# Attention values with the turned weights standing still and 64 value columns moving

## The diff under test

In `values` the turned weights (`pT`, 128 rows of one head) become the stationary operand and 64 value columns of one head the moving one. The product then has tokens on the partitions and the head's 64 columns beside those of the other head. ScalarE copies the two banks to `att_o`, TensorE turns the four 128x128 blocks into bank 7 (`turn_heads`), and ScalarE copies them to `yT` (`heads_out`), counted by the new semaphore `y_out`. Those who waited for the last `att_out` now wait for the last `y_out`.

```diff
+    att_o = hT[:, 0:2, :]
+    y_pair = yT[:].rearrange("p (k c) t -> p k c t", k=2)
...
         def attended(i, past, k, u):
             act.wait_ge(*at("att_pv", at_unit(i, past, u + 2)))
-            act.copy(yT[:, bass.ds(i + (past + 8 * k), 1), :], ps[:, 6 + k, 0:T].unsqueeze(1)).then_inc(sem("att_out"), 1)
+            act.copy(att_o[:, k, :], ps[:, 6 + k, 0:T]).then_inc(sem("att_out"), 1)
+
+        def heads_out(i, past):
+            act.copy(y_pair[:, :, bass.ds(i + past, 1), :], ps[:, 7, :].rearrange("p (k t) -> p k t", k=2).unsqueeze(2)).then_inc(sem("y_out"), 1)
...
                 if u < 2 and past:
                     attended(i, past - 1, u, NU - 2 + u)
+                if u == 2 and past:
+                    heads_out(i, past - 1)
...
-        act.wait_ge(*at("att_out", 17))
+        act.wait_ge(*at("att_turned", at_unit(0, 8, 2)))
+        heads_out(0, 7)
+        act.wait_ge(*at("y_out", 8))
...
-            if u == 3:
-                pe.wait_ge(*at("att_out", i * 2 + (2 * past + 1)))
-            dst = ps[:, 7 if br == "ban" else 6, P * t:P * (t + 1)]
+            if u == 3 and past:
+                pe.wait_ge(*at("y_out", i + past))
             for h in range(2):
-                cols = slice(DK * (1 - h), DK * (1 - h) + P)
+                dst = ps[:, 7 if br == "ban" else 6, P * t + DK * h:P * t + DK * (h + 1)]
...
-                        v, w = hyb["v_cmp"][0:n, g, cols], hyb["pT"][0:n, u % 2, h, :]
+                        v, w = hyb["v_cmp"][0:n, g, DK:2 * DK], hyb["pT"][0:n, u % 2, h, :]
                     else:
-                        v, w = hyb["v"][:, ("slc", "win", "ban").index(br), 2 * k + g, cols], hyb["pT"][:, u % 2, (t + 1) * h + k, :]
-                    ins = pe.matmul(dst, v, w, start=first, stop=(br in ("cmp", "ban") and h == 1 and (br == "cmp" or k == t)))
+                        v, w = hyb["v"][:, ("slc", "win", "ban").index(br), 2 * k + g, DK:2 * DK], hyb["pT"][:, u % 2, (t + 1) * h + k, :]
+                    ins = pe.matmul(dst, w, v, start=first, stop=(br in ("cmp", "ban") and (br == "cmp" or k == t)), skip_group_check=True)
...
+        def turn_heads(i, past):
+            pe.wait_ge(*at("att_out", i * 2 + (2 * past + 3)))
+            for k in range(2):
+                for t in range(NT):
+                    ins = pe.transpose(ps[:, 7, T * k + P * t:T * k + P * (t + 1)], att_o[:, k, P * t:P * (t + 1)], ident)
+            return ins
...
+                if u == 2 and past:
+                    turn_heads(i, past - 1)
                 turn_p(i, past, u, more)
...
-        pe.wait_ge(*at("att_out", 17))
+        turn_heads(0, 7).then_inc(sem("att_turned"), 1)
+        pe.wait_ge(*at("y_out", 8))
```

More of the change, by code:

```diff
@@ L134 @@
                 ("gdn_diff", 1), ("gdn_bg", 1), ("attn_out", 1), ("h_sums", 16), ("act_out", 1 + 11), ("x0_done", 0)),
-    "start_pe": (("bias_rows_ps", 1), ("vec_T", 1), ("mod_sum", 6), ("gate_sum", 4), ("wq_turned", 0)),
+    "start_pe": (("bias_rows_ps", 1), ("vec_T", 1), ("mod_sum", 6), ("gate_sum", 4), ("y_out", 8), ("wq_turned", 0)),
     "late_loads": (("cmp_w_in", 16 * 6), ("wq_in", 0)),
@@ L521, in _ @@
                 q = (step - 4) // 2
-                sp.wait_ge(*at("att_out", 17))
+                sp.wait_ge(*at("y_out", 8))
                 load("wq_in", wq_first[q], w1v["peer_wq_2"][:, KS * WQ_ORDER[q]:KS * (WQ_ORDER[q] + 1), 0:NB])
-        sp.wait_ge(*at("att_out", 17))
+        sp.wait_ge(*at("y_out", 8))
         load("norm_in", ask_gain, a["ffn_norm_2"].partition_broadcast(P))
@@ L2605, in _ @@
         out2_right(1)
-        vec.wait_ge(*at("att_out", 17))
+        vec.wait_ge(*at("y_out", 8))
         out2_left(0, 2, "out2_sums")
```

## What the kernel has to compute

```python
o_cmp = jnp.einsum('bghqc,bcgd->bqghd', p_cmp.astype(dt), vc_c)
...
o_slc = jnp.einsum('bghqk,bgqkd->bqghd', p_s.astype(dt), vs_g)
...
o_win = jnp.einsum('bghql,blgd->bqghd', p_w.astype(dt), vwin)
...
o_a = g[..., 0:1] * o_cmp + g[..., 1:2] * o_slc + g[..., 2:3] * o_win
...
o_b = jnp.einsum('bghql,blgd->bqghd', p_b.astype(dt), vbw)
return jnp.concatenate([o_a.reshape(B, Q_BLOCK, NSA_Q_W),
                        o_b.reshape(B, Q_BLOCK, SWA_Q_W)], axis=-1)
...
out = out.transpose(1, 0, 2, 3).reshape(B, S, MIX_WIDTH)
return out @ w_out
```

## Baseline

| | before |
|---|---|
| median of three runs | 3239.37 us |
| profiled execution, its time | 3237.59 us |
| profiled execution, its span | 3235.9 us |
| TensorE matmul (PE) busy | 2726.6 us, 84% of the span |
| TensorE weight load (PEld) busy | 1619.1 us, 50% |
| VectorE (DVE) busy | 1984.8 us, 61% |
| ScalarE (ACT) busy | 441.4 us, 14% |
| GpSimd (POOL) busy | 925.7 us, 29% |

### Its profile

One profiled execution on the slowest core, in us unless ns is written; L12 is line 12 of the kernel. 1 busy time (PEld: TensorE's weight loads), 2 busy tenths in 40 slices (PEclk: granted clock), 3 DMA queues, 4 the chain that ended last, 5 costly groups with the idle time before them and its releaser, 6 DMA issues.

```text
span 3235.9 us, 26357 instructions
## 1 busy us (share of the span) xinstructions
PE 2726.6 (84%) x9138; PEld 1619.1 (50%) x9138; DVE 1984.8 (61%) x3010; ACT 441.4 (14%) x1071; POOL 925.7 (29%) x713
## 2 busy tenths in 40 slices
PE   5999997989999999999999996878766666666666
PEld 3444665578888884445558474434322222222222
DVE  5655466288766655544027668666666776777655
ACT  1000123121111110002028121000000001000001
POOL 2111200000000000000014026556565666565664
PEclk9999888999999999999999997889878888888888
DMA  9999540457555555555350569999999999999998
GB/s 375 358 398 398 196 134 27 167 191 253 182 168 168 169 169 169 178 172 175 121 178 1 184 231 417 419 419 421 422 421 422 421 416 402 422 421 422 421 421 355
DMA packets 250244, 922.89 MB, mean 285 GB/s; under 512 B 16731, under 2 KB 44579, under 8 KB 183843
## 3 DMA queue, kind: packets, MB, share of 16 engines
q0 software_dynamic: 99840, 637.57, 48.1%
q1 hardware_dynamic: 149893, 283.44, 26.1%
q10 hardware_dynamic: 416, 0.66, 0.1%
HBM read 918.41 MB, written 8.44 MB: 286 GB/s over the span
## 4 chain that ended last, share of the span: by engine, by line
PE 57%; DMA 21%; DVE 11%; POOL 5%; issue 4%; ACT 2%; POOLq 0%; DVEq 0%; ACTq 0%
PE ps L1497 16%; PE ps L1127 11%; DMA arena<-in_peer_v,proj 10%; PE ps L1543 8%; PE ps L1891 6%; DMA proj<-in_peer_v,proj 6%; DMA arena<-in_peer_u,proj 4%; PE ps L1169 3%; POOL proj L626 3%; PE ps L1741 3%; PE ps L1253 1%; DVE arena L2701 1%; POOL arena L626 1%; DVE proj L2701 1%; PE ps L1265 1%
## 5 line engine op out<-in xcount | busy, mean ns | idle before, releaser
L1891 PE MATMUL ps<-arena,gates 128*128 128x512 f32 x516 | 368.1, 879 | 366.3 <-DMA arena<-in_peer_v,proj 252.7
L1891 PE MATMUL ps<-proj,gates 128*128 128x512 f32 x992 | 449.6, 598 | 37.6 <-DMA proj<-in_peer_v,proj 37.5
L1891 PEld LDWEIGHTS ps<-arena,gates 128*128 128x128 f32 x516 | 143.0, 291 | 584.9 <-issue 455.8
L2701 DVE CUSTOM_DVE_ANT_0 proj<-proj,yT 128x2048 f32<-128x2048 f32 x128 | 291.7, 2291 | 229.4 <-DMA proj<-in_peer_u,proj 228.9
L1127 PE MATMUL ps<-ring,hT 128*128 128x512 f32 (+3 forms) x960 | 372.2, 550 | 1.8 <-DVE arena L2412 1.8
L2701 DVE CUSTOM_DVE_ANT_0 arena<-arena,yT 128x2048 f32<-128x2048 f32 x128 | 292.1, 2291 | 119.3 <-DMA arena<-in_peer_u,proj 115.7
L1891 PEld LDWEIGHTS ps<-proj,gates 128*128 128x128 f32 x992 | 184.6, 190 | 288.2 <-issue 287.1
L1127 PEld LDWEIGHTS ps<-ring,hT 128*128 128x128 f32 x960 | 179.3, 191 | 191.3 <-issue 164.4
L626 POOL DMA_INDIRECT arena<-in_peer_u,proj x128 | 200.6, 1567 | 233.8 <-PE ps L1809 119.2
L626 POOL DMA_INDIRECT proj<-in_peer_u,proj x128 | 232.6, 1817 | 97.4 <-DVE proj L2701 54.4
L1497 PE MATMUL ps<-arena,yT 128*128 128x256 f32 x1056 | 242.3, 379 | 0.0
(11 more groups left out here) (500 smaller groups left out, 3740.7 us busy)
## 6 DMA issues: line engine op xcount, KB each, us to landing
arena<-in_w_mod POOLq DMA_DIRECT2D x80, 1024.0 KB, 10.0
ring<-in_ffn_w_gate SPq DMA_DIRECT2D x44, 1024.0 KB, 5.2
ring<-in_ffn_w_up SPq DMA_DIRECT2D x44, 1024.0 KB, 5.2
ring<-in_ffn_w_down SPq DMA_DIRECT2D x88, 512.0 KB, 5.2
ring<-in_w_in SPq DMA_DIRECT2D x40, 1024.0 KB, 8.9
ring<-in_w_out SPq DMA_DIRECT2D x16, 1024.0 KB, 5.4
proj<-in_w_mod POOLq DMA_DIRECT2D x16, 1024.0 KB, 6.0
ring<-in_w_out SPq DMA_DIRECT2D x32, 512.0 KB, 4.6
```

The source lines that it names most:

```text
L1891: ins = pe.matmul(ps[:, 4 * t + b, :], diag[:, j, :], row_slots[n % ROWS][:, NB * b:NB * (b + 1)], start=(h == 0 and j == 0), stop=(h == H ...
L2701: vec.tensor_tensor_reduce(slot, slot, xs[:, g // HEADS], 1.0, 0.0, ALU.mult, ALU.add, peer["h16"][:, 0, r:r + 1]).then_inc(sem(f"free{n % ...
```

## A guess before measuring

TensorE was taken to set the attention stage's pace, busy 13.55 of 14.00 us a head. Added turns of 0.6 us over seven heads (4.2 us) plus 1.5 us at the end gave about +6 us: 3245 us, range 3240 to 3252.

## Timing with the edit

Run time stayed within half a per cent, up by 0.31%.

The changed kernel takes 3248.98 us (median of 8 runs, 3244.86 to 3250.69) against 3238.83 us before (8 runs): a ratio of 1.0031, 95% interval 1.0020 to 1.0042, or 10 us slower. The profiled execution took 3247.6 us with a span of 3245.7 us.

What follows compares the result with a forecast made beforehand.

Steps and rivals of the forecast that it cites:

- The sum of +6 us: Attention stage: 4.2 us for added turns over seven heads plus 1.5 us after the last head, about +6 us.
- Halving the columns does not shorten the values: The 352 value instructions: halved moving columns save nothing, as 128-column weights follow each other at 0.12 us each regardless.
- Four added turns cost 0.6 us a pass: Each head on TensorE: four turns about 0.5 us, waiting for the second copy about 0.1 us more.
- After the last pass 1.5 us for turns, copy and handover: After the last head, nothing covers turns of 0.7 us, the copy of 0.59 us and a handover: 1.5 us.

## Afterwards

### Why the prediction was right in direction and short in size

The prediction was 3245 us, range 3240 to 3252; measured were 3248.98 us, 10 us over the 3238.83 us of before. The sum of +6 us had the turns and copies nearly right; that the range held the other 4 us is luck, since no term in it stands for what cost them.

**The main cause.** Two things of about equal size make up the 10 us: the turns and copies that the change adds to a TensorE that sets the pace, and TensorE's clock, which in the last of the eight passes fell to 1.2 GHz and with 64 moving columns did not return before the product with `w_out` had run for nearly 3 us. In the profiled executions 8.9 us were lost between the first score and the last matmul of that product: 3.1 us in the passes before the last, 1.75 us behind them at full clock (the last pass and its end take 12.84 us before and 14.59 us after when the wait there is filled with spare turns), and about 4.05 us by the clock: what is left of the 4.3 us lost up to the product, 2.55 us, and 1.5 us in the product itself. The medians agree to about 1 us: with that wait filled in both kernels 5.35 us are left between them (3239.06 and 3244.41 us), although the filled changed kernel still held 3.4 us of low clock in the product; the turns and copies with the operands of before cost 4.4 us; and 128 moving columns in the last pass alone, everything else as changed, gave 3242.91 us, 6.1 us less than the changed kernel.

**"Halving the columns does not shorten the values": right at full clock.** Eight value loads take 0.97 us with 128 and with 64 moving columns, and exchanging the operands with nothing else added shortened a pass from 14.09 to 14.04 us. The spacing is (0.97 - 0.19) / 7 = 0.111 us, one load of 0.19 us taken off. The Trainium skill, "TensorE: Matmul & The Clock Gate", section "LDWEIGHTS (loading the stationary operand)", gives a load as its columns divided by 1.2, in ns, which makes an estimate of 107 ns for 128. The trace agrees, with 111 ns at full clock.

**"Four added turns cost 0.6 us a pass": right, slightly high.** Six passes grew from 84.71 to 87.89 us, 0.53 us each.

**"After the last pass 1.5 us for turns, copy and handover": right at full clock.** With the wait for GpSimd filled by spare turns, the product follows 1.33 us later on the last value matmuls than in the filled kernel before (1.80 us against 0.47 us from the end of the last value matmul to the product's first).

**The step that failed was what it left out.** The sum took the clock as full throughout, because the rows of a middle pass show 1.00. The last pass has no scores of a next pass to fill TensorE's waits: there the clock fell, in the kernel before as well, for 3.4 us. The prediction missed that with 64 moving columns, which cost nothing at full clock, the low stretch came out longer: 10.2 us with the operands exchanged and nothing else added and 13.7 us in the changed kernel, against 3.4 us in both kernels with 128 columns and exchanged operands. And where 3.4 us had been covered by VectorE's sums (with the wait filled the kernel before did not get faster: 3239.06 against 3239.07 us), 13.7 us lie open, since they reach into the product.

**What stays open.** Each low stretch is read from one execution of its kernel, and the clock does not fall in every one: with the turns alone and the operands of before TensorE waited 1.63 us, nearly as long, and kept 2.4 GHz. How often it falls, and the share of the clock in a median, is known only from the differences of medians, 4 to 6 us, with intervals that touch. The mean granted clock of every whole execution says a little more, though not where in the kernel it was lost. It was 0.917 to 0.920 in the changed kernel's eight. With 128 columns everywhere the two slowest (3247.78 and 3248.68 us) had 0.919 and the two fastest (3240.29 and 3240.82 us) 0.923 and 0.924, so the low clock still differs between executions there. Why the clock came back later with 64 columns is not shown.

### What to carry to other kernels

Cutting the moving columns of a small matmul saved nothing here, where loads of 128 columns set the pace (eight took 0.97 us with 128 and with 64 columns); count the loads, and count each turn that a new layout needs as one more. Look at the granted clock where a pipelined stage drains as well as in its middle: a change that was neutral at full clock went with a longer low stretch there (13.7 against 3.4 us), and the work behind it paid. Before counting the clock as a loss, see which engine the next stage waits for; here VectorE had hidden the short fall of the kernel before.

### What the runs showed of the hardware

At 1.2 GHz eight value loads of 128 columns took 1.83 us, at 2.4 GHz 0.97 us.

TensorE looked busy nearly all the while at the low clock: 9.50 of 10.60 us with 64 moving value columns in the changed kernel, at 0.50, and it was at 1.00 again only when the 512-column matmuls of the product had run for nearly 3 us. With 128 value columns everywhere, 3.00 of 3.00 us busy, the same stage was back at 1.00 after 3.4 us. Each is one execution. The Trainium skill, "TensorE: Matmul & The Clock Gate", section "What's actually happening", says that the gate is set by how busy the engine has been recently. The falls after the waits of 1.15 and 1.73 us agree; the long stretch at 0.50 with TensorE busy for 9.50 of 10.60 us is not what that sentence leads one to expect.
